# Both ends of a two-layer hybrid decoder step: x loaded first, the last two output units by token halves

## What was changed

At the front SyncE issues the loads of x ahead of those of the parameters, the sample rows in the middle of them. The turns of layer 0's parameters move behind those of x, into another bank of `mp`. VectorE copies three of the four row groups before the row factors; its parameter copies move behind the diagonals, the angles behind the normalised tiles. ScalarE computes the exponents and sines of layer 0 around the memory columns and no longer ahead of the squares.

At the end the last two output units are computed in four halves: both units for token half 0, then both for token half 1. Squares of the last layer's `xT` tiles are taken tile by tile during the products and added up on VectorE; the sums over channels come from matmuls with a column of ones. Token groups 0 and 1 are turned, scaled and stored around the last half unit; groups 2 and 3 and the sample rows follow it.

```diff
@@ -340,12 +341,13 @@
                 for ri, src in enumerate((state_ssm_re, state_ssm_im)):
                     sp.dma_start(srow[:, ri, :], src[l].rearrange("b (q e) p -> (b q) (e p)", e=2)).then_inc(sm["s_in"], 16)
 
-            param_loads(0)
             xp = x_prompt[0].rearrange("(c i s) d -> s c i d", s=2, i=4)
             for i in range(4):
                 for s in range(2):
                     sp.dma_start(xrow[s * C:(s + 1) * C, i, :], xp[s, :, i, :]).then_inc(sm[f"x_in{i // 2}"], 16)
-            sp.dma_start(xsrow[:, :], x_sample[:, 0, :]).then_inc(sm["xs_in"], 16)
+                if i == 1:
+                    sp.dma_start(xsrow[:, :], x_sample[:, 0, :]).then_inc(sm["xs_in"], 16)
+            param_loads(0)
             def ring_load(src, c):
 
                 sp.wait_ge(w_staged_free, c + 1)
@@ -577,7 +579,7 @@
             sp.dma_start(grow[:, :], final_norm_g.rearrange("(o d) -> o d", o=1).to_broadcast([P, D])).then_inc(sm["g_in"], 16)
             yp = y_prompt[0].rearrange("(c i s) d -> s i c d", s=2, i=4)
             for i in range(4):
-                sp.wait_ge(sm["fin_y"], i + 2)
+                sp.wait_ge(sm["fin_y"], (1, 2, 4, 5)[i])
                 for s in range(2):
                     sp.dma_start(yp[s, i], yrow[s * C:(s + 1) * C, i, :]).then_inc(sm["fin_out"], 16)
             sp.wait_ge(sm["fin_y"], 6)
@@ -587,9 +589,10 @@
 
         @block.gpsimd
         def _(pool):
+            pool.memset(stat[:, 4:5], 1.0).then_inc(sm["consts"], 1)
             pool.memset(ones[:, :], 1.0).then_inc(sm["consts"], 1)
             pool.memset(ident[:, :], 0.0).then_inc(sm["consts"], 1)
-            pool.wait_ge(sm["consts"], 2)
+            pool.wait_ge(sm["consts"], 3)
             pool.affine_select(out=ident[:, :], in_=ident[:, :], compare_op=ALU.not_equal, fill=1.0, base=0,
                                pattern=[[-1, P]], channel_multiplier=1).then_inc(sm["consts"], 1)
             pool.sem_inc(w_staged_free, SLOTS)
@@ -656,14 +659,12 @@
 
                 wait(pe, l, "dt_wide", 1)
                 wait(pe, l, "p_in", 16 * 10)
-                transpose(mp[:, 2, 0:80], prow[:, :], 80)
-                transpose(mp[:, 2, P:P + TAPS * ET], cwrow[:, :], TAPS * ET)
-                last = transpose(mp[0:2 * H, 2, 256:256 + Q], drow[:, :], Q)
+                transpose(mp[:, 1, 0:80], prow[:, :], 80)
+                transpose(mp[:, 1, P:P + TAPS * ET], cwrow[:, :], TAPS * ET)
+                last = transpose(mp[0:2 * H, 1, 256:256 + Q], drow[:, :], Q)
                 last.then_inc(sm["par_tr"], 1)
 
-            pe.wait_ge(sm["consts"], 3)
-            param_turns(0)
-            wait(pe, 0, "par_ev", 1)
+            pe.wait_ge(sm["consts"], 4)
             for i in range(4):
                 if i >= 2:
                     pe.wait_ge(sm["x_ev"], i - 1)
@@ -677,6 +678,7 @@
                 last = transpose(mp[:, 0, k * NB:(k + 1) * NB], xsrow[:, k * P:(k + 1) * P], NB)
             last.then_inc(sm["x_tr"], 1)
             pe.wait_ge(sm["x_ev"], 4)
+            param_turns(0)
             pe.wait_ge(sm["dg_done"], 1)
             for i in range(4):
                 pe.matmul(mp[:, 2 + i // 2, (i % 2) * P:(i % 2 + 1) * P], ones[:, :], dg[:, i, :], start=True, stop=True)
@@ -1047,19 +1049,54 @@
                                                          start=(k == 0 and i == 0), stop=(k == ET - 1 and i == 2))
                             last.then_inc(sm["b_ready"], 1)
 
-                for j in range(KT):
+                for j in range(KT if l + 1 < LAYERS else KT - 2):
                     split_product(j % 2, use["out"] + j // 2, l * UNITS + unit["out"] + j, m_hi, m_lo, "m_done")
                     if j == 4 and l + 1 < LAYERS:
                         param_turns(l + 1)
 
 
-            pe.wait_ge(sm["x_sum"], LAYERS * KT)
-            for i in range(4):
+            def last_unit(pair, a):
+
+                if a == 0:
+                    wait(pe, LAYERS - 1, f"acc_free{pair}", use["out"] + 4)
+                for k in range(KT):
+                    c = 2 * (LAYERS * UNITS - 2 + pair) + k // HK
+                    if a == 0 and k % HK == 0:
+                        pe.wait_ge(w_staged_free, c + SLOTS + 1)
+                    for p, (w, x) in enumerate(((w_hi, m_hi), (w_lo, m_hi), (w_hi, m_lo))):
+                        last = pe.matmul(acc_ps[pair][:, a, 0:HC], w[:, c % SLOTS, (k % HK) * P:(k % HK + 1) * P], x[:, k, a, :],
+                                         start=(k == 0 and p == 0), stop=(k == KT - 1 and p == 2))
+                last.then_inc(acc_ready[pair], 1)
+
+            def token_turns(i):
+
                 for k in range(KT):
                     last = transpose(token_banks(i)[:, k // 4, (k % 4) * P:(k % 4 + 1) * P],
                                      xT[:, k, i // 2, (i % 2) * P:(i % 2 + 1) * P], P)
                 last.then_inc(sm["fin_tr"], 1)
-            pe.wait_ge(sm["fin_y"], 2)
+
+            def row_sums(out, a):
+
+                pe.wait_ge(sm["sq_sum"], 2 + a)
+                for i in range(2):
+                    last = pe.matmul(out[:, i:i + 1], sq[:, 0, a, i * P:(i + 1) * P], ones[:, 0:1], start=True, stop=True)
+                last.then_inc(sm["row_sq"], 1)
+
+            last_unit(0, 0)
+            last_unit(1, 0)
+            last_unit(0, 1)
+            pe.wait_ge(sm["x_sum"], LAYERS * KT - 1)
+            row_sums(acc_ps[0][:, 0, :], 0)
+            token_turns(0)
+            token_turns(1)
+            last_unit(1, 1)
+            pe.wait_ge(sm["x_sum"], LAYERS * KT)
+            pe.wait_ge(sm["row_var"], 3)
+            token_turns(2)
+            pe.wait_ge(sm["fin_y"], 3)
+            row_sums(mp[:, 2, :], 1)
+            pe.matmul(mp[0:NB, 3, 0:1], sqc[:, :], ones[:, 0:1], start=True, stop=True).then_inc(sm["row_sq"], 1)
+            token_turns(3)
             for k in range(KT):
                 last = transpose(mp[0:NB, k // 4, (k % 4) * P:(k % 4 + 1) * P], xsc[:, k, :], P)
             last.then_inc(sm["fin_tr"], 1)
@@ -1084,15 +1121,15 @@
                 for k in range(first, end):
                     act.activation(memg[:, k, :], memn[:, k, :], ACT.Copy, scale=vec[:, 56 + k:57 + k]).then_inc(sm["memg_done"], 1)
 
-            exponents(0)
-            sines(0)
             for i in range(4):
+                if i == 2:
+                    act.wait_ge(sm["consts"], 1)
+                    act.wait_ge(sm["xs_in"], 16)
+                    steps.run(act.activation(memn[0:NB, 0:4, :].rearrange("p k m -> p (k m)"), xsrow[:, :], ACT.Square,
+                                             accum_out=stat[0:NB, 4:5]))
                 act.wait_ge(sm[f"x_in{i // 2}"], 64)
                 steps.run(act.activation(memn[:, 0:4, :].rearrange("p k m -> p (k m)"), xrow[:, i, :], ACT.Square,
                                          accum_out=stat[:, i:i + 1]))
-            act.wait_ge(sm["xs_in"], 16)
-            steps.run(act.activation(memn[0:NB, 0:4, :].rearrange("p k m -> p (k m)"), xsrow[:, :], ACT.Square,
-                                     accum_out=stat[0:NB, 4:5]))
             act.sem_inc(sm["row_sq"], 1)
             act.wait_ge(sm["row_var"], 1)
             act.activation(stat[:, 16:21], stat[:, 16:21], ACT.Sqrt).then_inc(sm["row_rt"], 1)
@@ -1168,7 +1205,9 @@
                     if l == 0 and k in (4, 5):
                         memory_rows(k - 4)
                 if l == 0:
+                    exponents(0)
                     memory_columns()
+                    sines(0)
 
                 def keep_keys():
 
@@ -1405,10 +1444,10 @@
                     wait(act, l, "x_sum", j + 1)
                     act.activation(tile(sq, j), tile(xT, j), ACT.Square).then_inc(sm["sq_done"], 1)
 
-                for j in range(KT):
+                for j in range(KT if l + 1 < LAYERS else KT - 2):
                     ready(j % 2, use["out"] + j // 2, unit["out"] + j)
+                    square(j)
                     if l + 1 < LAYERS:
-                        square(j)
                         if j == 4:
                             exponents(l + 1)
                         if j == 5:
@@ -1418,17 +1457,22 @@
                             memory_scale(l + 1, 4 * (j - 5), 4 * (j - 4))
 
 
-            for i in range(4):
-                act.wait_ge(sm["fin_tr"], i + 1)
-                act.activation(yrow[:, i, :], token_banks(i).rearrange("p b c -> p (b c)"), ACT.Square,
-                               accum_out=stat[:, i:i + 1]).then_inc(sm["row_sq"], 1)
-            act.wait_ge(sm["row_var"], 3)
-            act.activation(stat[:, 8:12], stat[:, 8:12], ACT.Sqrt).then_inc(sm["row_rt"], 1)
-            act.wait_ge(sm["fin_tr"], 5)
-            act.activation(ysr[:, :], mp[0:NB, 0:2, :].rearrange("p b c -> p (b c)"), ACT.Square,
-                           accum_out=stat[0:NB, 16:17]).then_inc(sm["row_sq"], 1)
-            act.wait_ge(sm["row_var"], 4)
```

(104 more changed lines are left out.)

## What the kernel has to compute

```python
def rmsnorm(x, g):
    xf = x.astype(jnp.float32)
    y = xf * lax.rsqrt(jnp.mean(xf * xf, axis=-1, keepdims=True) + EPS) * g.astype(jnp.float32)
    return y.astype(x.dtype)
...
    h = rmsnorm(x, p['norm_g'])
    u_a, z_a, u_b, z_b, q, z_x, g_a, g_b, g_x = jnp.split(h @ p['w_in'], IN_SPLITS, axis=-1)
    ...
    m = jax.nn.sigmoid(g_a) * o_a + jax.nn.sigmoid(g_b) * o_b + jax.nn.sigmoid(g_x) * o_x
    x = x + (m @ p['w_out']).astype(x.dtype)
...
    y_prompt = rmsnorm(xp, final_norm_g)
    y_sample = rmsnorm(xs, final_norm_g)
```

## Where the time went without the edit

| what | value |
|---|---|
| time of the profiled execution | 1183.88 us |
| its span | 1182.1 us |
| mean granted TensorE clock | 0.965 of full speed |
| PE (TensorE) busy | 1104.3 us, 93% |
| DVE (VectorE) busy | 812.3 us, 69% |
| POOL (GpSimd) busy | 468.2 us, 40% |
| ACT (ScalarE) busy | 425.1 us, 36% |
| DMA moved | 155.01 MB, mean 131 GB/s |
| chain that ended last | PE 64%, DVE 19% of the span |
| first parameter load issued | 0.74 us |
| last matmul of the last output unit | ends at about 1162.65 us |

### One profiled run, no edit

How to read it: one execution, slowest core, us unless ns; L and a number is a source line. 1 busy time by engine, 2 the same in 40 slices (tenths; PEclk the granted TensorE clock), 3 DMA queues, 4 the chain that set the end, 5 groups by cost and what they waited for, 6 DMA issues and landing times.

```text
span 1182.1 us, 20442 instructions
## 1 busy us (share of the span) xinstructions
PE 1104.3 (93%) x8266; PEld 1034.4 (88%) x8266; DVE 812.3 (69%) x1209; ACT 425.1 (36%) x718; POOL 468.2 (40%) x329
## 2 busy tenths in 40 slices
PE   4999998999899999999989899989989999999995
PEld 3749997989899999999956899878989999999994
DVE  4868899797947685344489889988794848744412
ACT  4612543234353442222333245313444445222222
POOL 1027545364223314444312845537332332444440
PEclk9899999899899999999999899989998999999998
DMA  8265314964217733444534342378631484244422
GB/s 213 82 196 155 118 51 118 265 173 124 90 46 139 187 117 122 129 126 139 164 107 139 118 147 73 108 231 189 133 108 46 112 188 134 81 134 136 146 89 73
DMA packets 225300, 155.01 MB, mean 131 GB/s; under 512 B 48690, under 2 KB 201706, under 8 KB 223142
## 3 DMA queue, kind: packets, MB, share of 16 engines
q1 hardware_dynamic: 220454, 144.14, 44.1%
q10 hardware_dynamic: 4752, 9.57, 2.3%
HBM read 130.38 MB, written 24.24 MB: 131 GB/s over the span
## 4 chain that ended last, share of the span: by engine, by line
PE 64%; DVE 19%; POOL 3%; SPq 3%; ACT 3%; DMA 2%; issue 2%; DVEq 0%; ACTq 0%
PE acc L711 41%; PE mp L1046 12%; POOL w_lo L603 3%; DVE cacc L1446 3%; PE mp L752 3%; DVE X L1440 2%; DVE s L1440 2%; PE mp L953 2%; SPq L456 2%; PE mp L652 1%; DVE wt L1440 1%; PE acc L1027 1%; PE mp L923 1%; DVE V L1440 1%; PE mp L814 1%
## 5 line engine op out<-in xcount | busy, mean ns | idle before, releaser
L603 POOL TENSOR_TENSOR w_lo<-w_st,w_hi 128x512 fp32r<-128x512 f32 x288 | 448.0, 1562 | 611.8 <-ACT w_hi L1132 611.2
L1132 ACT CAST w_hi<-w_st 128x512 fp32r<-128x512 f32 x288 | 177.5, 620 | 565.5 <-PE acc L711 390.9
L711 PE MATMUL acc<-h_hi,w_hi 128*128 128x260 f32 x1600 | 333.2, 290 | 7.7 <-POOL w_lo L603 7.7
L711 PE MATMUL acc<-h_lo,w_hi 128*128 128x260 f32 x1600 | 325.4, 285 | 0.0
L711 PE MATMUL acc<-h_hi,w_lo 128*128 128x260 f32 x1600 | 325.2, 285 | 0.0
L711 PEld LDWEIGHTS acc<-h_hi,w_hi 128*128 128x128 f32 x1600 | 251.4, 192 | 16.0 <-issue 15.2
L711 PEld LDWEIGHTS acc<-h_hi,w_lo 128*128 128x128 f32 x1600 | 250.6, 191 | 0.0
L711 PEld LDWEIGHTS acc<-h_lo,w_hi 128*128 128x128 f32 x1600 | 250.0, 191 | 0.0
L1446 DVE SCALAR_TENSOR_TENSOR cacc<-vx,cw,cacc 128x512 f32<-128x512 f32 x232 | 187.0, 879 | 1.8
L1046 PE MATMUL mp<-br_hi,w_hi 128*128 128x260 f32 x384 | 78.6, 286 | 4.3 <-POOL w_lo L603 4.3
L1046 PE MATMUL mp<-br_hi,w_lo 128*128 128x260 f32 x384 | 78.6, 287 | 0.0
(11 more groups left out here) (301 smaller groups left out, 1465.6 us busy)
## 6 DMA issues: line engine op xcount, KB each, us to landing
w_st<-in_w_in SPq DMA_DIRECT2D x208, 256.0 KB, 3.2
g_scratch<-xT ACTq DMA_DIRECT2D x32, 260.0 KB, 2.6
xT<-g_scratch SPq DMA_DIRECT2D x8, 1040.0 KB, 5.6
kb<-in_cache_mem_k SPq DMA_DIRECT2D x16, 512.0 KB, 4.1
kb<-in_cache_mem_v SPq DMA_DIRECT2D x16, 512.0 KB, 4.8
w_st<-in_w_out SPq DMA_DIRECT2D x32, 256.0 KB, 2.8
x_scratch<-xT SPq DMA_DIRECT2D x2, 2080.0 KB, 10.3
xT<-x_scratch SPq DMA_DIRECT2D x4, 1040.0 KB, 5.7
```

Of the source, the lines that this page charges most:

```text
L603: pool.tensor_tensor(w_lo[:, slot, :], w_st[:, slot, :], w_hi[:, slot, :].bitcast(F32), ALU.subtract).then_inc(w_staged_free, 1)
L711: last = pe.matmul(acc_ps[pair][:, a, 0:HC], w[:, slot, kk * P:(kk + 1) * P], x[:, k, a, :], start=(k == 0 and p == 0), stop=(k == KT - 1 ...
L1132: act.copy(w_hi[:, c % SLOTS, :], w_st[:, c % SLOTS, :]).then_inc(w_hi_done, 1)
```

## On the chip

Run time stayed within half a per cent, down by 0.33%.

The changed kernel took 1180.12 us (median of 6 runs, 1178.1 to 1180.86) against 1183.78 us for the kernel before (1182.65 to 1185.27): a ratio of 0.9967, 95% interval 0.9955 to 0.9979, so 3.7 us less. 9.5 us less were forecast (1183.0 to 1173.5). The profiled execution's span fell from 1182.1 to 1178.8 us.

What follows compares the result with a forecast made beforehand. Serial chains were taken to bound both ends, products or VectorE the middle, paced by the front. Front 4.0 plus tail 5.8 gave 9.8 us, less 0.3 for handovers: 1173.5 us, range 1171.0 to 1177.0.

Steps and rivals of the forecast that it cites:

- x first, so the factors 4 us sooner: Front: with x issued near 0.74 instead of 4.79 us, x, squares, row factors and first tile move about 4 us ahead.
- The sines move behind the memory columns: Front: VectorE then waits for the sines, but is busy only 9.54 of the 20 us from 60 to 80, absorbing it.
- TensorE's work follows the first tiles: Front: TensorE's key and value work follows the first tiles, so a gain of 4 us was counted, allowing 2 to 4.5.
- The tail gives 5.8 us: End: with half units and half the stores already gone, the span ends near 1176.3 us, 5.8 us less.
- Slower only if the sines held back the memory columns or the convolution: Front: moved sines and exponents delay ScalarE's memory columns or the convolution beyond both gains, for instance 13 us: 1186 us; chance 0.02.

## Review

### Why the prediction was wrong

The kernel was forecast at 1173.5 us (1171.0 to 1177.0) and took 1180.12. The direction was right; the gain was 3.7 us against the kernel before beside it (1183.78 us) instead of 9.5. **The main cause: with ScalarE's sines moved back, VectorE's first convolution begins later (73.74 instead of 72.28 us), not sooner, and TensorE waits 7.21 us for what GpSimd can only do after it.** The convolution is a chain of 31 operations (taps) on VectorE for each channel tile; what GpSimd does is the subtraction that makes the low part of a weight chunk for TensorE. With the front's part alone the kernel took 1186.70 us against 1183.33, 3.4 us more, where 4 us less had been forecast; with the tail's part alone it took 1178.12 us. In all six traced kernels in which TensorE stopped for such a low part near 90 us, it restarted 22.4 us after the first convolution began, whether that was at 70.61 or at 73.95 us: the start of the convolution sets the restart.

- *x first, so the factors 4 us sooner.* The row factors, from which the first normalised tiles are made, came 3.0 us sooner (28.45 to 25.43 us), x's squares 4.2 us. Two copies of VectorE now stood right ahead of the diagonals that spread the factors (3.5 us sooner), and the diagonals took 3.59 instead of 3.06 us beside GpSimd's subtractions.
- *The sines move behind the memory columns, and VectorE's wait for them is taken up, since VectorE is busy only 9.54 us of 60 to 80 us.* This is the step that failed. The idle time was one gap of 9.82 us, from 62.45 to 72.28 us, in which GpSimd works from 65.24 us on. The wait for the sines (VectorE's powers of the step factors began at 50.59 instead of 45.81 us, while the rest of the front came some 3 us sooner) pushed the powers' last part into that gap, and there an operation on 16 columns was held for 6.69 us until GpSimd's run was over. Both together used up more than the gap: the convolution began at 73.74 instead of 72.28 us. With exponents, angles and sines moved ahead of the first tiles, where VectorE and ScalarE waited anyway, it began at 70.61 us and the kernel took 1176.92 us, 4.3 us less than the unaltered change beside it (1181.20). That it gains over the old front is not shown: its ratio to the kernel before was 0.9940, that of the tail alone 0.9955, and their intervals overlap.
- *TensorE's work follows the first tiles, so the gain reaches the end.* It did as far as the key and value products, which ended at 76.6 instead of 83.2 us (not all of it is the change's: the old front beside the new tail had them at 79.5 us, as the last value weights came sooner there and the clock did not fall behind the wait for them). Then TensorE stopped for 7.21 us, until 96.16 us: the low part of its next weights came from a GpSimd subtraction that lasted from 82.52 to 96.02 us, 13.50 instead of 1.29 us, while VectorE's taps ran one behind the other. Before, the same kind of subtraction was held too, for 6.88 us, and came 0.8 us before TensorE needed it; so the change did not bring in the block but moved its end 1.4 us later, to 96.02 from 94.58 us. With waits between the taps the same subtraction took 1.3 us, which shows that the taps kept it out; that kernel took 1181.49 us and gained nothing clear of noise over the whole change (1180.12 and 1181.20 us), as VectorE then ended the first convolution 10 us later and TensorE waited 6.94 us for what VectorE does behind the next one.
- *Nothing was said of TensorE's clock.* It fell in the stop of 7.2 us to the lower of its two levels (granted clock 0.50 from 92 to 100 us). The same 240 matmuls took 31.39 us after that stop, and 29.07 us in a kernel that restarted at the same time after 2.2 us: 2.3 us of the loss. At ScalarE's table load for the third group of attention exponentials (155.93 us before, 159.04 after) the change stands 3.1 us behind: 2.3 us are this clock, 0.8 us the later restart. With the front's part alone it is 3.4 us there (159.35 us), and 3.4 us was its loss in time.
- *The tail gives 5.8 us.* Right: 5.7 us by the trace, 5.2 us by the kernel with the tail's part alone. (The forecast's own terms, 1171.1 plus 5, give an end at 1176.1 and not at 1176.3 us.) The turns and row sums ahead of the last half unit cost 2.15 us (2.3 forecast), the way from the last product to the last row tiles 4.04 us (3.6 forecast).
- *Slower only if the sines held back the memory columns or the convolution.* That rival was named with the right mechanism, but taken as an outcome that needs a loss of 13 us; a loss of some 7 us against the front's forecast is what came.

The Trainium skill, "SBUF — State Buffer", section "Who interferes with whom", says that a VectorE instruction with two inputs in SBUF contends with a GpSimd instruction that reads SBUF; its section "SBUF: two separate sides" says that of such a pair the one that starts first gets the shared ports "for the whole instruction" and "the other fully blocks". By that rule the trace agrees on the pairing: the taps, which held a GpSimd subtraction, and the VectorE operation on 16 columns, which GpSimd's subtractions held, all have two inputs in SBUF. In length the trace differs from the rule, and the trace decides: the rule gives the ports for one instruction, but the block lasted through about 18 taps of 0.67 us, and on the other side through seven GpSimd operations (6.69 us; one of them a fill). Read for the change, the rule means that VectorE's idle time beside a GpSimd run isn't free, which the forecast took it to be.

What stays open: why GpSimd was kept out through 18 taps of the first convolution, and let in between those of the second one, where 21 taps took 21.30 us while subtractions of 1.3 to 1.8 us ran beside them. The only thing that a run showed to break the block is a wait of VectorE's. Open too is what decides whether a short stop costs TensorE its clock, as the numbers at the end show.

### What to carry to other kernels

Idle time of an engine in a stretch is slack only if nothing in it can hold up the work that moves in: look at where the gap lies and whether GpSimd runs beside it, since a 0.17 us operation of VectorE may come back 6.7 us later. When inputs are brought forward, follow the small serial chain that was finished early before (here table loads, sines, powers): moved behind larger work it becomes the chain that starts the next long stage. And price a stop of TensorE with what follows it: the stop of 7.2 us cost 2.3 us more in clock, and stops of 2.2 to 2.4 us cost nothing in two traces and 1.5 us in a third.

### What the runs showed of the hardware

- VectorE and GpSimd each held the other off for a whole run of operations, not one: a subtraction of 1.29 us took 13.50 us beside gapless taps of 0.67 us (6.88 us in the kernel before, where it began later), and a VectorE operation on 128x16 took 6.69 instead of 0.17 us beside seven GpSimd operations.
- When they did take turns, VectorE paid: 19 taps took 21.91 us instead of about 12.7 us (19 x 0.67).
- TensorE's granted clock was 0.50 after a stop of 7.21 us and stayed there for about the first 5 us of work (pairs of 128x260 matmuls at 0.64 us until 101 us, then 0.41); after stops of 2.21 and 2.40 us at that place (the kernels with the sines moved once more) it was 1.00, and the same 240 matmuls took 29.07 us.
- The length of a stop didn't decide this alone. With the tail's part alone a stop of 2.31 us at that place was followed by pairs at 0.64 us from 95 to 98.4 us (granted clock 0.72 from 96 to 100 us), and the 240 matmuls took 30.57 us. In the kernel before, a stop of 2.21 us ahead of the last value products gave 0.84 and 0.74 from 76 to 84 us, and those 8 matmuls took 5.40 us, where they took 3.70 us after a stop of 0.68.
